# A two-layer mixed-attention network on one core: modulation per chunk, gain rows by transfer, last rows over three engines, and another order of first loads

**Profile.** The page is one execution under the profiler, slowest core; times in us unless marked ns, Lnnn a source line. Parts: engine busy times, 40 slices in busy tenths (PEclk is TensorE's granted clock), DMA queues, the critical chain, the costliest instruction groups (busy, mean ns, idle before and its releaser), DMA issues. The chain is left out here.

```text
span 3386.7 us, 61424 instructions
## 1 busy us (share of the span) xinstructions
PE 3223.4 (95%) x23676; PEld 2720.9 (80%) x23676; DVE 2324.1 (69%) x4405; ACT 1591.2 (47%) x3166; POOL 194.2 (6%) x250
## 2 busy tenths in 40 slices
PE   7999999999999999999989989999989999999997
PEld 5885566777989988999978756667779899899997
DVE  6255675445588889888844567644447888988878
ACT  5343564554254554444443546545424545544432
POOL 0010121110000000000001011111100000000000
PEclk9998999999999999999989989999999999999998
DMA  7136102443033332222220530144312333222231
GB/s 280 28 114 224 62 26 100 167 169 89 31 100 104 94 99 80 92 86 86 79 91 25 184 110 1 43 176 156 131 45 75 98 100 95 90 87 84 85 112 55
DMA packets 158244, 334.72 MB, mean 99 GB/s; under 512 B 18651, under 2 KB 85501, under 8 KB 146566
## 3 DMA queue, kind: packets, MB, share of 16 engines
q1 hardware_dynamic: 146438, 246.91, 22.7%
q0 software_dynamic: 11520, 83.89, 7.0%
HBM read 315.32 MB, written 15.43 MB: 98 GB/s over the span
## 5 line engine op out<-in xcount | busy, mean ns | idle before, releaser
L2634 ACT CAST w_ffn_hi<-w_ffn 128x512 fp32r<-128x512 f32 x616 | 371.3, 618 | 259.1 <-DVE w_ffn L2817 127.6
L444 PE MATMUL psum<-h_lo,w_ffn_hi 128*128 128x256 f32 (+1 forms) x1408 | 406.6, 289 | 0.0
L2829 DVE TENSOR_TENSOR w_ffn_lo<-w_ffn,w_ffn_hi 128x1024 fp32r<-128x1024 f32 (+1 forms) x366 | 382.9, 1046 | 11.8 <-ACT w_ffn_hi L2634 11.7
L443 PE MATMUL psum<-h_forms_hi,w_ffn_hi 128*128 128x288 f32 x1232 | 364.2, 296 | 3.4 <-DVE w_ffn_lo L2829 3.4
L445 PE MATMUL psum<-h_forms_hi,w_ffn_lo 128*128 128x288 f32 x1232 | 363.6, 295 | 0.0
L443 PE MATMUL psum<-h_hi,w_ffn_hi 128*128 128x256 f32 x1232 | 348.6, 283 | 11.0 <-DVE w_ffn_lo L2829 9.1
L443 PE MATMUL psum<-ffn_act_hi,w_down_hi 128*128 128x288 f32 (+1 forms) x992 | 332.6, 335 | 20.9 <-DVE w_down_lo L2835 6.5
L445 PE MATMUL psum<-h_hi,w_ffn_lo 128*128 128x256 f32 x1232 | 346.7, 281 | 0.0
L445 PE MATMUL psum<-ffn_act_hi,w_down_lo 128*128 128x288 f32 (+1 forms) x992 | 326.6, 329 | 0.0
L444 PE MATMUL psum<-ffn_act_lo,w_down_hi 128*128 128x288 f32 (+1 forms) x992 | 326.0, 329 | 0.0
L429 DVE SCALAR_TENSOR_TENSOR xT<-psum,adaT,xT 128x512 f32<-128x512 f32 (+2 forms) x320 | 191.0, 609 | 126.7 <-PE psum L445 123.3
(11 more groups left out here) (466 smaller groups left out, 7539.3 us busy)
## 6 DMA issues: line engine op xcount, KB each, us to landing
w_ffn<-in_w_gu SPq DMA_DIRECT2D x352, 256.0 KB, 2.6
w_ada_pair<-in_w_ada SPq DMA_DIRECT2D x40, 1024.0 KB, 5.7
w_down<-in_w_down SPq DMA_DIRECT2D x192, 192.0 KB, 2.4
residual_kept<-xT SPq DMA_DIRECT2D x2, 4352.0 KB, 20.0
xT<-residual_kept SPq DMA_DIRECT2D x2, 4352.0 KB, 14.1
w_ada_first<-in_w_ada SPq DMA_DIRECT2D x8, 1024.0 KB, 18.5
w_in_T<-in_w_in_T SPq DMA_DIRECT2D x12, 512.0 KB, 4.4
w_down<-in_w_down SPq DMA_DIRECT2D x48, 128.0 KB, 2.1
```

What stands on the lines that cost most here:

```text
L443: pe.matmul(o, wh, xh, start=first, stop=False)
L444: pe.matmul(o, wh, xl, start=False, stop=False)
L2634: act.copy(WGH[:, (j + 1) % NR].bitcast(F32R), wg(WGR, m, i)[:, 0]).then_inc(s_wh, 1)
L2829: dve.tensor_tensor(wg(WGL, m, i, n).bitcast(F32R), wg(WGR, m, i, n), WGH[:, r:r + n], ALU.subtract).then_inc(s_wl, n)
```

**Starting point.**

| | before |
|---|---|
| median of 3 runs | 3386.62 us (3381.26 to 3389.07) |
| profiled execution: its own time, and its span | 3388.48 us, 3386.7 us |
| TensorE matmul busy | 3223.4 us (95%) |
| VectorE busy | 2324.1 us (69%) |
| ScalarE busy | 1591.2 us (47%) |
| GpSimd busy | 194.2 us (6%) |
| mean granted TensorE clock | 0.978 |

**Task.**

```python
def _layer(x, ada, ...):                       # DEPTH = 2, prompt of 1024 tokens, 8 sequences of 8 sample tokens
    shift1, scale1, gate1, shift2, scale2, gate2 = jnp.split(ada, 6, axis=-1)
    h = x * (1 + scale1) + shift1              # the first modulation
    gq, gk, gv, gg, glr, lx, lgate, dq, dkv, kr_raw = jnp.split(h @ w_in, split_at, axis=-1)
    ...                                        # o_gla, o_lru, o_mla; o_mla by prompt attention over q_all, ckv, kr
    q_all = jnp.einsum('btr,rhd->bthd', _rms_norm(dq, mla_q_norm_g), mla_w_uq)
    ...
    mix = jnp.concatenate([o_gla, o_lru, o_mla], axis=-1) @ w_out
    x = _layer_norm(ALPHA * x + gate1 * mix, ln1_g, ln1_b)
    h2 = x * (1 + scale2) + shift2
    g_ff, u_ff = jnp.split(h2 @ ffn_w_gu, 2, axis=-1)
    f = (jax.nn.silu(g_ff) * u_ff) @ ffn_w_down
    return _layer_norm(ALPHA * x + gate2 * f, ln2_g, ln2_b)

def reference(...):
    x = _layer_norm(x, ln_in_g, ln_in_b)
    for l in range(2):
        ada = silu(c) @ w_ada[l] + b_ada[l]
        x, *states = _layer(x, ada, ...)
```

**Patch.** The modulation of the input is taken out of the start stage (all but chunks 0 and 1) and out of the first layer's feed-forward stage (the last tokens), and put into the input projections, one chunk ahead of its rounding. In the second layer chunk 0 is split in two parts, tokens 0 to 511 first. In the start stage the fourth product with the modulation's weights comes ahead of the third turning of rows. The last norm's gain and bias are written to memory as one row, and read back on all 128 partitions. Its last five blocks of rows come in another order; two finishings are taken from between the residual additions, and for three blocks ScalarE scales and GpSimd adds the bias. In prompt attention w_uq is loaded ahead of w_uv, is waited for at its first use, and an exponential of one column runs ahead of the first softmax. In gated linear attention one copying step moves ahead of the last block's work.

```diff
 # input projections
-            k_0 = 1 if layer[0] == 0 else 0
+            k_0, m_0, t_m = (1, 2, 0) if layer[0] == 0 else (0, 0, TB0_IN)      # TB0_IN = 512
...
     # PE
                     for k in range(KD):
                         if k >= k_0:
-                            pe.wait_ge(s_hl, k + 1 - k_0)
                             pe.wait_ge(s_bl, k + 1 - k_0)
+                        if k == 0 and k_0 == 0:
+                            pe.wait_ge(s_hf, 2)
+                        elif k >= k_0:
+                            pe.wait_ge(s_hl, k + 1 - k_0)
                         for g in range(8):
+                            if k == 0 and k_0 == 0 and g == 4:
+                                pe.wait_ge(s_hl, 1)
...
     # ACT
+                    def modulated(k):
+                        act.activation(HT[:, k, t_m:TP], XT[:, k, t_m:TP], ACT.Identity, bias=ADA[:, M_SH1 + k, 0:1],
+                                       scale=ADA[:, M_SC1 + k, 0:1]).then_inc(s_ma, 1)
                     for k in range(k_0, KD):
                         act.copy(wbh(k).bitcast(F32R), WBR[:, k]).then_inc(s_bh, 1)
-                        act.copy(HIN[:, k].bitcast(F32R), HT[:, k]).then_inc(s_hh, 1)
+                        if k == 0:
+                            act.copy(HIN[:, 0, 0:t_m].bitcast(F32R), HT[:, 0, 0:t_m]).then_inc(s_hf, 1)
+                        if k >= m_0 and k % 2 == 0:
+                            modulated(k)
...
+                        t0 = t_m if k == 0 else 0
+                        act.copy(HIN[:, k, t0:T].bitcast(F32R), HT[:, k, t0:T]).then_inc(s_hh, 1)
     # DVE: odd chunks and the samples of every chunk, one chunk ahead of the rest's subtraction
+                        if k == 0:
+                            dve.wait_ge(s_hf, 1)
+                            dve.tensor_tensor(HIL[:, 0, 0:t_m].bitcast(F32R), HT[:, 0, 0:t_m], HIN[:, 0, 0:t_m],
+                                              ALU.subtract).then_inc(s_hf, 1)
+                        if m_0 <= k + 1 < KD:
+                            modulated(k + 1)
...
 # prompt attention
+                    sp.dma_start(WUQ, of("mla_w_uq")).then_inc(s_inq, 16)
                     sp.dma_start(WUV, of("mla_w_uv")).then_inc(s_inv, 16)
-                    sp.dma_start(WUQ, of("mla_w_uq")).then_inc(s_inq, 16)
...
-                    pe.wait_ge(s_inq, 16)
...
+                            if i < AHEAD:
+                                pe.wait_ge(s_inq, 16)                            # in project(), kind "q"
...
+                    act.activation(EXP1, EPS[:, 0:1], ACT.Exp)
 # output and feed-forward, SP
+                    if final:
+                        sp.dma_start(GROW.rearrange("(m p) -> p m", p=P), PRM[:, Q_LN2G:Q_LN2G + 16],
+                                     allow_slow_non_contiguous=True).then_inc(s_gd, 16)
                     sp.wait_ge(s_om, KD + 10)
                     pair_in(0)
+                    if final:
+                        sp.wait_ge(s_gd, 16)
+                        sp.dma_start(GBR.rearrange("p a d -> p (a d)"), GROW.partition_broadcast(P)).then_inc(s_gk, 16)
     # PE, ACT, DVE at the stage's start
-                    if final:
-                        pe.wait_ge(s_gd, 1)
-                        for j in range(4):
-                            ins = pe.matmul(bank(j), ones, GBD[:, 4 * j:4 * j + 4].rearrange("p m n -> p (m n)"),
-                                            start=True, stop=True)
-                        ins.then_inc(s_gp, 1)
-                        pe.wait_ge(s_gk, 1)
...
-                        act.copy(GBR.rearrange("p a d -> p (a d)"), bank(0, 4)).then_inc(s_gk, 1)
...
-                        dve.tensor_tensor(GBD, ident.unsqueeze(1).to_broadcast([P, 16, P]), bc(PRM[:, Q_LN2G:Q_LN2G + 16], P),
-                                          ALU.mult).then_inc(s_gd, 1)
     # ACT and DVE at the stage's end, first layer: modulation out; last layer:
-                            if q == NQ - 1 and u == KD + 5:
-                                if final:
-                                    finish2(dve, lk2, 4)
...
-                            if q == NQ - 1 and u == KD + 6 and final:
-                                finish2(dve, lk2, 5)
...
+                        gain2(dve, 4)
+                        invert2(dve, 4)
+                        gain2(dve, 5)
+                        invert2(dve, 5)
+                        stats2(dve, lk2, 6)
+                        gain2(dve, 6)
+                        stats2(dve, lk2, 7)
+                        invert2(dve, 6)
+                        gain2(dve, 7)
+                        invert2(dve, 7)
+                        stats2(dve, lk2, 8)
+                        shift2(dve, 7)
+                        gain2(dve, 8)
+                        invert2(dve, 8)
+                        shift2(dve, 8)
...
+            def scale(act, blk):                                                 # blocks 4, 5, 6
...
+                act.mul(y_row(blk)[0:n], y_row(blk)[0:n], RS[0:n, blk % 2, :]).then_inc(sc, 1)
+            def pool_shift(pool, blk):
...
+                pool.tensor_tensor(y_row(blk)[0:n], y_row(blk)[0:n], halves(b_row[0:n]), ALU.add).then_inc(yp, 1)
 # start stage, PE
                         ada(j)
+                    ada(3)
                     rows_turned(2)
-                    ada(3)
                     rows_turned(3)
```

More of the change, by code:

```diff
@@ L243, in halves, with row_norm @@
             return v.rearrange("p (a x) -> p a x", a=2)
-        def row_norm(name, y_row, g_row, b_row, added, yc):
-            tr, st, sq, nm = (sem(name + x) for x in ("_rows_in_psum", "_mean_var", "_std", "_row_scaled"))
-            before = {6: 4}
+        def row_norm(name, y_row, g_row, b_row, added, yc, yp):
+            tr, st, sq, nm, nr, sc = (sem(name + x) for x in (
+                "_rows_in_psum", "_mean_var", "_std", "_row_gained", "_rstd", "_row_scaled"))
+            before = {8: 4}
             def ln_psum(blk):
-                return bank(LN2_ROWS[blk], 2)
+                return bank(LY_ROWS[blk], 2)
             def turn(pe, blk):
-                n = rows(LT_ORDER[blk])
+                n = rows(LY_ORDER[blk])
                 added(pe, blk)
@@ L263, in stats @@
             def stats(dve, lk, blk):
-                n, v = rows(LT_ORDER[blk]), ln_psum(blk)
+                n, v = rows(LY_ORDER[blk]), ln_psum(blk)
                 dve.wait_ge(tr, blk + 1)
@@ L270, in root, with gain @@
             def root(act, blk):
-                n = rows(LT_ORDER[blk])
+                n = rows(LY_ORDER[blk])
                 act.wait_ge(st, blk + 1)
                 act.activation(SD[0:n, blk % 2, 0:1], MV[0:n, blk % 2, 1:2], ACT.Sqrt, bias=EPS[0:n, 0:1]).then_inc(sq, 1)
-            def finish(dve, lk, blk):
-                n = rows(LT_ORDER[blk])
+            def gain(dve, blk):
+                n = rows(LY_ORDER[blk])
                 dve.wait_ge(st, blk + 1)
@@ L279, in finish, with invert, shift @@
                                          halves(g_row[0:n]), ALU.subtract, ALU.mult).then_inc(nm, 1)
+            def invert(dve, blk):
+                n = rows(LY_ORDER[blk])
+                if blk - 2 in Y_POOL:
+                    dve.wait_ge(sc, Y_POOL.index(blk - 2) + 1)
                 dve.wait_ge(sq, blk + 1)
-                lk(dve.reciprocal(RS[0:n, blk % 2, :], SD[0:n, blk % 2, 0:1]))
+                dve.reciprocal(RS[0:n, blk % 2, :], SD[0:n, blk % 2, 0:1]).then_inc(nr, 1)
+            def shift(dve, blk):
+                n = rows(LY_ORDER[blk])
+                dve.wait_ge(nr, blk + 1)
                 dve.wait_ge(nm, blk + 1)
@@ L284, in finish @@
                                          ALU.mult, ALU.add).then_inc(yc, 1)
+            def finish(dve, lk, blk):
+                gain(dve, blk)
+                invert(dve, blk)
+                shift(dve, blk)
+            def scale(act, blk):
+                n = rows(LY_ORDER[blk])
+                act.wait_ge(nr, blk + 1)
+                act.wait_ge(nm, blk + 1)
+                act.mul(y_row(blk)[0:n], y_row(blk)[0:n], RS[0:n, blk % 2, :]).then_inc(sc, 1)
+            def pool_shift(pool, blk):
+                n = rows(LY_ORDER[blk])
+                pool.wait_ge(sc, Y_POOL.index(blk) + 1)
+                pool.tensor_tensor(y_row(blk)[0:n], y_row(blk)[0:n], halves(b_row[0:n]), ALU.add).then_inc(yp, 1)
             def free(pe, blk):
                 pe.wait_ge(nm, blk + 1)
-            return turn, stats, root, finish, free
+            return turn, stats, root, finish, free, gain, invert, shift, scale, pool_shift
         def group_norm(name, zr, g_col, b_col, sh, sc, added, rows_at, back_psum):
@@ L576, in build @@
         assert o <= o_xt + KD * T * 4
+        TB0_IN = 512
         TSEQ = (2, 3, 0, 1, 4, 5)
@@ L607, in stage_in @@
             s_rest = sem("consts_in")
-            k_0 = 1 if layer[0] == 0 else 0
+            k_0, m_0, t_m = (1, 2, 0) if layer[0] == 0 else (0, 0, TB0_IN)
```

(121 more changed lines are left out.)

25 lines of the change are left out of this document (9 added, 16 removed).

**After the run.** New time over old: 0.9934, so faster.

The kernel with the change took 3358.97 us (median of 10 runs, 3350.31 to 3373.28), the kernel before 3384.51 us (median of 10 runs, 3377.09 to 3391.31): 25.5 us less by the medians. The ratio is 0.9934, with a 95% interval of 0.992 to 0.9948, which is 22.3 us, and 17.6 to 27.1 us, of 3384.5. The predicted 3360 us lies 1 us from the median. The intervals are wide because single runs of either kernel spread over 14 to 23 us.

What follows compares the result with a forecast made beforehand. The prediction took the kernel as one long TensorE chain (95% busy), where only idle handovers or an end set by another engine count. Five terms summed to 26.5 us, from 3386.6 to 3360 us, range 3352 to 3369.

Steps and rivals of the forecast that it cites:

- The gain rows go off the path: Start of the last layer's output stage: gain rows by transfer leave the first product needing nothing new, about 10.7 us less.
- The slower way: Gain transfer in 2048 four-byte pieces holds the queue, first feed-forward weights 30 us late: about 3390 us; chance of slower 0.02.
- The end: Last norm: finishings moved behind the residual additions, last transposes about 5 us earlier, VectorE's remaining chain longer; 4.5 us gained.
- The first layer's start: Start stage: last two selector products follow at once, and the modulation behind them moves under TensorE's work; 3.5 us gained.
- The second layer's projections: TensorE idle 7.68 us before them: fewer modulations before the stage's end and a first half-chunk give 3.5 us.
- Prompt attention: Exponential table load of 1.28 us behind a wait, and TensorE's 1.74 us wait for w_uq: 4.3 of 6 us gained, two layers.

**Why the prediction was right, and which of its terms were mis-sized.**

The main cause of the measured 25.5 us is that TensorE waits less at the handovers between stages, and the largest piece is the start of the last layer's output stage. Its first product came 13.0 us after the last product of the stage before, and comes 2.2 us after it now; with the gain rows by transfer as the only edit that gap was 2.1 us, and the kernel took 3375.0 us instead of 3384.5 us. The gap was not all idle: before, it held this product of TensorE, which is no longer made.

```profile
2472.00 6.59 PE L2565 MATMUL psum<-gain_diagonals,consts 128*128 128x512 f32 x8 [4.45 <-DVE gain_diagonals L2776]
```

The prediction summed five terms.

1. *The gain rows go off the path: 10.7 us.* Right at the handover: 10.8 us in the whole change. About 0.6 us of it goes again at once, as the stage's first 24 products take 7.8 to 7.9 us in the four kernels with the transfer and 7.2 us in the four without. The slower way that the prediction named, the transfer of 2048 four-byte pieces holding the queue, did not come about: the transfer was issued at 2460.93 us, in 1.83 us, landed at 2474.83 us, and the next weights were not issued until 2542.45 us.

2. *The end, 4.5 us.* Right in mechanism, too large: from the first product of the last feed-forward products to the end of the kernel it is 3.2 us less, and 3.3 us with the last norm's part alone. The last addition does end 5.2 us earlier in this stretch, for the predicted 5. But VectorE's chain behind it, for which the prediction took off 0.5 us, is 14.15 us long instead of 12.70 us. It took the three shifts handed to ScalarE and GpSimd as free, and one of the shifts left on VectorE runs beside GpSimd's last addition, and took 2.13 us instead of 1.28 us. With that shift moved behind the addition the end stretch took 36.7 us instead of 37.6 us, so this is 0.9 of the missing 1.3 us. Most of the rest is the last store: from VectorE's end to the kernel's end it is 4.8 us instead of 4.3 us.

3. *The first layer's start, 3.5 us.* A little too small: the first projection product came at 49.3 us instead of 53.6 us, 4.2 us earlier. The selector products, of which the last two follow at once now, end 3.7 us earlier. With the modulation's part alone the first projection product came at 49.4 us; five traces without this part have it at 53.3 to 56.2 us.

4. *The second layer's projections, 3.5 us.* Too small: from the last residual addition to the first product it is 18.2 us instead of 22.8 us, 4.6 us, and 18.1 us with the modulation alone. Modulations on VectorE and ScalarE stood ahead of these engines' last copies out of PSUM, so the stage's end moved: the first rounding of the new stage starts 16.2 us after that addition instead of 19.8 us. The first half-chunk gives the other 1.0 us.

5. *Prompt attention, 4.3 us over both layers.* Too small at the place itself: the head of the stage, up to its first product with the values, took 41.4 and 40.5 us on average in four traces without this part and 36.7 and 37.0 us on average in three with it, together 8.3 us. Two things were missed. The wait for the query weights w_uq, for which the prediction took 1.74 us in each layer, is not fixed: in the four traces without this part it was 3.1, 3.0 and 1.4 us and nothing in the first layer, and 1.7, 2.9 and 0.9 us and nothing in the second. And waiting also cost clock. These rows of the timeline are TensorE's in the first layer, of the kernel before:

```profile
341.05 3.65 PE L1606 MATMUL psum<-ckvT,w_uk 128*128 128x512 f32 x4 [3.13 <-DMA w_uq<-in_mla_w_uq]
...
357.76 3.41 PE L1668 MATMUL psum<-w_uv,ckvT 128*128 128x512 f32 x4 [2.08 <-ACT v L1750]
```

The four key products behind the wait take 3.65 us at a granted clock of 0.53, and the four value products behind a wait that the table load had made longer 3.41 us at 0.56, near half clock (1.2 of 2.4 GHz); after the change each four take 1.98 us, at full clock. The key products were slow behind the three longest waits alone (2.9 to 3.1 us). The value products took 1.98 to 3.68 us behind their wait of 2.1 to 2.4 us, and always 1.98 us behind the 0.8 to 1.1 us that are left of it. The Trainium skill (ScalarE: Activation LUTs, What ACT_TABLE_LOAD costs) has about 1.28 us for the load, which the trace shows, and a drain of about 1.38 us with every switch, which it does not: the early load starts 0.02 us after the copy ahead of it, and the exponential behind it 0.01 us after the load.

By these stretches the sum would be 10.8 + 3.2 + 4.2 + 4.6 + 8.3 = 31.1 us, more than the 25.5 us that were measured, and than the upper end of its interval. That the prediction's 26.5 us came within 1 us is therefore luck: three terms were 5.8 us too small together, one 1.3 us too large, and the kernel gave something back for which the prediction had no term. Run alone, the four parts gave 8.5, 6.4, 5.4 and 4.4 us by the ratio, 24.7 us together, each with an interval 11 to 13 us wide.

Rows show where most of it went. The three traces with the moved modulation run at half clock in two places of each layer. The first is in the input projections, behind small products of a gate that take 2.4 us: the next 24 products take 7.4 us instead of 5.9 us. This came in 6 of 6 layers with the moved modulation and in 3 of 10 without it, two of them in the kernel with all but the modulation; so the move is not needed for it, but may make it likelier. The second is in gated linear attention, whose program on TensorE the modulation does not change at this place. These are the same 16 products in the first layer, of the kernel before, at full clock, and of the kernel after, at a granted clock of 0.56 from this row to 308.36 us:

```profile
305.91 1.05 PE L477 MATMUL psum<-w_ada_pair,cT 128*9 128x256 f32 x16
```

```profile
304.48 1.77 PE L505 MATMUL psum<-w_ada_pair,cT 128*9 128x256 f32 x16
```

They and the three groups behind them take 4.1 us instead of 2.6 us, in all 6 layers with the moved modulation; of the 10 without it nine took 2.6 us and one 3.7 us. Together the two places cost 6.2 us over both layers, of the modulation's 8.8 us at its two handovers, and 31.1 - 0.6 - 6.2 = 24.3 us is close to what was measured. This is an estimate from single executions, and why the clock falls at these places no run shows. The times do not settle it: alone, the modulation is worth 6.4 us by the ratio (interval 1 to 12 us), and taken out of the whole change 2.8 us by the medians and nothing by the ratios.

Stages whose program is the same also last longer or shorter with the clock from one execution to the next: gated linear attention of the first layer took 93.9 to 100.9 us in the five traces in which its program is that of before. These are the rows of a view by windows (stretch, its length, busy time of TensorE matmul, its weight load, VectorE, ScalarE and GpSimd, granted clock, DMA share, GB/s), of the kernel before and of the kernel with the gain rows by transfer alone:

```profile
231.00:331.00 100.00, 88.18 (x1033) 51.21 (x1033) 52.11 (x141) 39.56 (x114) 4.90 (x5) 0.86 0.67 238
```

```profile
230.00:324.00 94.00, 82.54 (x1049) 50.46 (x1048) 51.91 (x147) 38.80 (x112) 4.91 (x5) 0.95 0.72 263
```

At a granted clock of 0.86 the stage takes 6 us more. In the profiled execution after, it took 102.2 us at 0.87, more than in any other. The change also moves one copying step of this stage, for which the prediction had no term and which was never run alone; two other kernels with that step moved took 95.4 us at 0.95 and 100.2 us at 0.88, so these traces show no cost of it, and do not exclude a small one.

**What to carry to other kernels.**

Where one engine is busy 95% of the span, look at the gaps between its stages: a table that is needed 500 us later, but made at a stage's start because it was convenient there, cost 10.8 us, and a transfer did the same work off the path. A wait can cost more than its length, where the products behind it run at half clock (3.65 us instead of 1.98 us here), so price it by the whole stretch, from the first product before to the first beyond, and not by the idle time alone; and read the wait in more than one execution, as one of them showed 3.1 us where another showed none. A gain at a handover is not yet a gain at the end: compare the stages behind it, whose program is the same, and their clock. When work is handed to GpSimd, put beside it those VectorE passes that read one large operand from PSUM, and behind it those that read two from SBUF.

**What the runs showed of the hardware.**

- A VectorE pass over 128x1024 fp32 elements with both large inputs in SBUF took 2.13 us beside a GpSimd addition and 1.28 us without; passes with one large input in PSUM took 1.28 us beside the same kind of addition. The Trainium skill (SBUF — State Buffer, Who interferes with whom) says that a VectorE instruction with two SBUF inputs contends with a GpSimd instruction that reads SBUF, and one with at most one SBUF input, outside VectorE's 2-port modes, does not; the traces agree. The GpSimd addition itself took 2.34 us.
- The time of a run goes with its mean granted clock: the ten runs of the kernel after go from 3350.31 us at 0.985 to 3373.28 us at 0.976. The difference between two single runs of one kernel, 23 us, is nearly as large as the whole gain of 25.5 us.
- TensorE's granted clock fell to half at the same two places of each layer in all three traces with the moved modulation: behind the gate products (24 products in 7.4 us instead of 5.9 us), and in gated linear attention (16 products in 1.8 to 1.9 us instead of 1.05 us).
